# A tenth ring slot paid for with half the DMA scratch, and two gate tiles moved behind the gathers

**Trace summary.** The page is one execution under the profiler, slowest core; times in us unless marked ns, Lnnn a source line. Parts: engine busy times, 40 slices in busy tenths (PEclk is TensorE's granted clock), DMA queues, the critical chain, the costliest instruction groups (busy, mean ns, idle before and its releaser), DMA issues.

```text
span 566.2 us, 7206 instructions; the slowest of 8 cores (558.5 to 566.2 us)
## 1 busy us (share of the span) xinstructions
PE 335.4 (59%) x2642; PEld 203.1 (36%) x2642; DVE 173.0 (31%) x296; ACT 86.5 (15%) x186; POOL 206.9 (37%) x149
## 2 busy tenths in 40 slices
PE   2799999869999998975655000000000456566477
PEld 2777868649888875831012000000000000000022
DVE  0900611140322743100000765776777100000011
ACT  2533234233323322100011000000000000000001
POOL 0884657506214640000000153975499323230000
PEclk9899999898999999996575555555555755555569
DMA  8999999989969999999999999999999999999992
GB/s 230 340 341 338 337 343 320 323 279 333 343 205 328 363 303 308 335 336 344 348 341 309 347 342 343 344 340 311 335 343 347 341 342 336 323 342 346 333 351 102
DMA packets 27348, 182.82 MB, mean 323 GB/s; under 512 B 3313, under 2 KB 3857, under 8 KB 6321
## 3 DMA queue, kind: packets, MB, share of 16 engines
q1 hardware_dynamic: 17810, 114.97, 60.3%
q0 software_dynamic: 9216, 67.11, 35.0%
q10 hardware_dynamic: 288, 0.27, 0.3%
HBM read 182.09 MB, written 0.26 MB: 322 GB/s over the span
## 4 chain that ended last, share of the span: by engine, by line
DMA 52%; PE 31%; DVE 7%; issue 4%; POOL 3%; ACT 3%; DVEq 0%; ACTq 0%; POOLq 0%; SPq 0%
DMA later<-in_u,expert_index 16%; DMA later<-in_v,expert_index 15%; DMA ring<-in_w_k 9%; DMA ring<-in_w_query 9%; PE bank L883 5%; PE bank L1003 5%; PE bank L946 3%; PE bank L942 3%; PE bank L943 3%; PE bank L1027 3%; POOL w_lo L391 2%; DMA gains<-in_gains 2%; DVE later L845 2%; PE bank L1174 1%; DMA ring<-in_w_ki 1%
## 5 line engine op out<-in xcount | busy, mean ns | idle before, releaser
L1174 PE MATMUL bank<-later,work 128*32 128x512 f32 x160 | 36.6, 1015 | 156.7 <-DVE work L850 133.2
L391 POOL TENSOR_TENSOR w_lo<-ring,w_hi 128x512 fp32r<-128x512 f32 (+1 forms) x68 | 89.5, 1336 | 81.3 <-ACT w_hi L425 80.2
L883 PE MATMUL bank<-ring,own_t 128*32 128x512 f32 x448 | 66.9, 719 | 19.2 <-DMA ring<-in_w_query 15.1
L1174 PEld LDWEIGHTS bank<-later,work 128*32 128x32 f32 x160 | 4.8, 140 | 187.9 <-issue 187.9
L368 POOL DMA_INDIRECT later<-in_u,expert_index x20 | 39.2, 1959 | 89.0 <-DVE expert_index L834 65.5
L942 PE MATMUL bank<-x_hi,w_hi 128*128 128x256 f32 x256 | 67.0, 293 | 6.8 <-ACT w_hi L425 3.7
L943 PE MATMUL bank<-x_lo,w_hi 128*128 128x256 f32 x256 | 65.4, 287 | 0.3 <-issue 0.3
L942 PEld LDWEIGHTS bank<-x_hi,w_hi 128*128 128x128 f32 x256 | 50.2, 196 | 9.8 <-issue 9.7
L425 ACT ACTIVATE w_hi<-ring 128x512 fp32r<-128x512 f32 (+1 forms) x68 | 38.7, 611 | 89.2 <-DMA ring<-in_w_k 56.5
L845 DVE SCALAR_TENSOR_TENSOR later<-later,work 128x2048 f32<-128x2048 f32 x20 | 45.9, 2296 | 19.7 <-DMA later<-in_u,expert_index 19.5
L943 PEld LDWEIGHTS bank<-x_lo,w_hi 128*128 128x128 f32 x256 | 50.1, 196 | 0.1
(11 more groups left out here) (205 smaller groups left out, 346.0 us busy)
## 6 DMA issues: line engine op xcount, KB each, us to landing
ring<-in_w_k SPq DMA_DIRECT2D x16, 1024.0 KB, 20.2
ring<-in_w_q SPq DMA_DIRECT2D x16, 1024.0 KB, 20.9
ring<-in_w_query SPq DMA_DIRECT2D x16, 1024.0 KB, 24.2
ring<-in_w_out SPq DMA_DIRECT2D x15, 1024.0 KB, 14.7
ring<-in_w_v SPq DMA_DIRECT2D x10, 1024.0 KB, 18.5
ring<-in_w_gate SPq DMA_DIRECT2D x9, 1024.0 KB, 26.4
ring<-in_w_idx SPq DMA_DIRECT2D x16, 520.0 KB, 13.8
later<-in_w_v SPq DMA_DIRECT2D x5, 1024.0 KB, 13.4
```

The lines of the kernel that those rows point to most:

```text
L391: nc.gpsimd.tensor_tensor(WL[:, u, 0:n], w, WH[:, u, 0:n].bitcast(F32), ALU.subtract).then_inc(lo_ready, 1)
L883: ins = mm(blocks(bank, b), lhsT, w[:, BW * b:BW * (b + 1)], start=first, stop=last)
L1174: ins = mm(blocks(PEERBANK, b), DG[:, g, :], PICKED[pick_slot(n)][:, BW * b:BW * (b + 1)], start=g == 0, stop=g == PICKS - 1)
```

**Old kernel.**

- profiled execution, its own time: 567.84 us
- span of its slowest core: 566.2 us (cores: 558.5 to 566.2)
- TensorE busy: 335.4 us (59%)
- GpSimd busy: 206.9 us (37%)
- VectorE busy: 173.0 us (31%)
- ScalarE busy: 86.5 us (15%)
- DMA: 182.82 MB, mean 323 GB/s
- hardware queue of the weights, share of 16 engines: 60.3%
- software queue of the gathers, share of 16 engines: 35.0%

**Task.**

```python
def reference(...):                                # x (1, 256, 2048) float32, one layer
    proj = rms_norm(h, norm_mix) @ w_in            # q, k, v of both groups, indexer q, k, w
    out_a = chunked_relpos_attention(qa, ka, va, rel_bias)
    out_b = dsa_attention(qb, kb, vb, qi, ki, wi)  # indexer -> top 64 keys
    h = h + concat([out_a, out_b]) @ w_out
    h = h + peer_ffn(rms_norm(h, norm_ffn), peer_query, sub_keys, expert_u, expert_v)
    gate = sigmoid(rms_norm(h, norm_ple) @ ple_gate)
    return h + gate * (p @ ple_proj)

def peer_ffn(x, w_query, sub_keys, expert_u, expert_v):
    # per token and each of 8 heads: the best 16 of 128 x 128 experts
    u_sel, v_sel = expert_u[expert], expert_v[expert]       # gathered rows of 2048 floats
    act = gelu(einsum('btd,bthkd->bthk', x, u_sel))
    return einsum('bthk,bthkd->btd', softmax(sc) * act, v_sel)
```

**Patch.** The ring has ten slots instead of nine. Its 8 KB per partition come from the scratch of the DMA descriptors, whose size is now given as 8192 instead of being left at its default. Nine gate tiles, all of them in the ring, are issued ahead of the gathers. Gates 9 and 10, which had their two places (the `yt` area) loaded ahead of the gathers, keep these places but are now the first two of the late tiles, so LATE has nine tiles; they are issued when 30 of the 32 v rows have been used.

```diff
-RING = 9
+RING = 10
+EARLY = 9
+SCRATCH = 8192
...
-LATE_FROM = 29
+LATE_FROM = 30
...
-LATE = [("gate", k) for k in range(RING + 2, KC)] + [("proj", 0), ("proj", 1)]
-BESIDE = [("v", t) for t in (12, 13, 10, 14, 11, 15)] + [("out", 8), ("gate", RING), ("gate", RING + 1)] + LATE
+LATE = [("gate", k) for k in range(EARLY, KC)] + [("proj", 0), ("proj", 1)]
+BESIDE = [("v", t) for t in (12, 13, 10, 14, 11, 15)] + [("out", 8)] + LATE
...
-    areas += [PICKED[pick_slot(2 * PICKS - SLOTS + j)] for j in range(len(LATE))]
+    areas += [PICKED[pick_slot(2 * PICKS - SLOTS + j)] for j in range(len(LATE) - 2)]
...
-    nc = bass.Bass("TRN2", target_bir_lowering=False)
+    nc = bass.Bass("TRN2", target_bir_lowering=False, dynamic_dma_scratch_size=SCRATCH)
```

**Outcome.** Faster: a run takes 0.69% less time than it did.

The kernel with the change took 564.26 us, the median of 4 runs (563.87 to 564.43), against 568.1 us (4 runs, 567.12 to 569.08): a ratio of 0.9931, 95% interval 0.9913 to 0.995. Timed again beside one of the experiments it had 0.9947 (0.9927 to 0.9967). It is faster, by 3.8 us where 7.3 us were forecast (and by 2.6 us when it was timed again). The profiled execution took 564.43 us; its slowest core has a span of 562.8 us (cores: 556.4 to 562.8).

The account below looks back on a forecast made before the run. Weight and row transfers bound the kernel from 14 to about 554 us; 6.6 us at the end plus 2 to 3 for the slot, less 1.5, was put at 7.3 us gained: 560.6 us, range 556.5 to 565.5.

Parts of the forecast that it names:

- What sets the time: From 14 to about 554 us weight and row transfers bind, about 340 GB/s; gain only where the DMA is idle.
- The tenth slot: Near 160 to 165 us, one more 1 MB tile goes out, kept until the query tiles: 2 to 3 us gained.
- The tail: After the last landing at 554.6 us, product and adds end the span at 559.6 us, 6.6 less than before.
- The landing: End of the weight transfers, put at 554.6 us from the DMA share: 0.92 until 555 us, then 0.03.
- The product: TensorE's last projection product after the last landing, about 1.1 us.
- The end: From the last adds to the end of the kernel, 3.9 us (566.2 - 562.3).
- What was taken off: At the hand-over from gathered rows to late tiles, 1.5 us subtracted from the gain for a thinner queue.
- The v rows: Before the end, two tiles fewer ahead of the gathers bring the v rows forward by 6.3 us; TensorE begins near 530.
- The sigmoid: At the end of the kernel, its time is hidden.
- The rival: Halved scratch makes GpSimd wait before issuing gathers, 0.2 us on each of 64, ending near 573 us; slower 0.08.

Follow-up runs that it names:

- one of the experiments: Nine gate tiles ahead of the gathers, nine late tiles from 30 used v rows, nine slots and old scratch, against the kernel before: 566.39 us, ratio 0.9962.

**Why the prediction was right in its direction and twice too large.**

**What sets the time.** Right: the forecast said that the DMA bounds the kernel from 14 to about 554 us, that the change leaves the bytes as they are, and that it can gain only where the DMA is idle and behind its end. In both traces 182.82 MB move, the packets take 541 us of each engine (the time of all packets divided by 16, mean of the cores: 541.1 before, 541.7 after), and the last weight packet ends at 553.1 us before and 553.3 after. The Trainium skill, "DMA: Bandwidth & Descriptors", Where 436 GB/s comes from, puts the limit of loads from HBM near 358 GB/s for a core; the traces stay a little under it, at 338 GB/s while packets are under way (182.82 MB in 541.1 us before).

**The main cause of the gain** is the move of two gate tiles from ahead of the gathers to behind them. Before, TensorE began its 16 gate and 2 projection tiles only at 544 us, behind the last v row, and was still working through them when the DMA had ended: 9.4 us from the last weight packet to the end of the span. With two tiles fewer ahead, the last gathered row lands 9 us earlier (525.7 against 534.8 us), TensorE catches up with the transfers, and what is left behind the last weights is 6.4 us. This alone, with nine slots and the old scratch, had a ratio of 0.9962 (0.9945 to 0.9978) where the whole change, timed beside it, had 0.9947 (0.9927 to 0.9967). The saved 3.0 us of tail are most of the 3.8 us measured. The late tiles were also issued one used row later, at 30 instead of 29, and no run takes the two apart. The last row came 3.2 us sooner after the one before it than in the kernel before, but TensorE then waited 3.6 us for its last three weight tiles (1.79, 1.23 and 0.55), so that, by an estimate from these rows, a later last row would mostly have been hidden in these waits.

**The tenth slot: the step that failed.** The forecast counted 2 to 3 us for it: one more 1 MB tile goes out while TensorE uses no weight tile (145 to 160 us), and "what is read ahead here is kept until the query tiles". The slot did fill the gap, from 3.5 us idle to 1.0, but the lead was not kept. At 205 us SyncE comes to v tile 13, whose place is the space of the split x, and it can be loaded only when TensorE has used the last key part. With nine slots and with ten, everything ahead of it in the order is out by then, and it is issued at the same time (204.9 and 205.0 us, mean of the cores). So the DMA now runs dry for longer in front of that wait: 4.8 us idle from 200 to 260 us instead of 1.5. Ten slots alone had a ratio of 0.9998 (0.998 to 1.0016). The proof from the other side: the same 8 KB used as a place for v 13 itself, so that this tile need not wait, brought the last weights to 550.9 us and the kernel to 561.68 us, a ratio of 0.9892 (0.9862 to 0.9923), where nine slots with the same late tiles and no such place had 565.1 us beside it.

**The tail: the right mechanism, mis-sized.** The forecast ended the span 5.0 us behind a last landing at 554.6 us: 1.1 us of product and 3.9 us from the adds to the end. Two sizes were off, by 2.15 and by 1.0 us, and they add up.
- The landing. 554.6 was read from a stretch with a DMA share of 0.92 to 555 us and 0.03 behind it; but the 0.03 were the last packets. On that core the last weight packet ended at 555.7 us, which nothing waited for before the change. On the slowest core with the change it ended at 556.3 us, and the product began at 556.75: 1.15 us of misreading, 0.5 between the two traces, and 0.5 from the packet to the product. The Trainium skill, "DMA: Bandwidth & Descriptors", Why a DMA increments its semaphore by 16 and not by 1, says that the engines of a transfer finish independently and only the full count means that all has landed; the trace agrees in that the product waited until 556.75 us, behind the end of the very last packet, while the DMA share from 555 us on was only 0.03.
- The product. It took 1.94 us and the adds began 2.13 us after its start, where 1.05 us had been read from the trace before. There TensorE had worked without a break from 550 to 560 us and had a granted clock of 1.00 (2.4 GHz); now it is busy for 1.99 of the 5 us from 550 us on, waits between tiles, and has 0.50 (1.2 GHz) from 555 to 560 us. The waits and the low clock come together here; no run takes them apart.
- The end, 3.9 us from the adds, was as forecast.

Together 556.75 + 2.13 + 3.9 = 562.8 us, the span, against the 559.6 us that the forecast had ahead of the slot's gain.

**What was taken off.** The forecast subtracted 1.5 us for a thinner queue between the rows and the late tiles. Nothing was added there: the idle from the last gather packet to the last weight packet is 1.3 us, 1.9 before. The forecast's terms were 6.6 us for the end, 2 to 3 for the slot and 1.5 off; that makes 7.1 to 8.1 us, and 7.3 was put down. Without the slot and without the 1.5, and with the 3.2 us that the tail was mis-sized, 6.6 - 3.2 = 3.4 us are left, and the slowest core's span fell by 3.4 us (the time by 3.8). It was luck that the 1.5 us taken off for something that did not happen hid over half of the 2.5 us that the slot did not give.

**The v rows.** Right: the rows were to come at least 6.3 us earlier, and the last row, late by the share that the late tiles took, was to win some of its delay back. The last row was used at 529.25 us instead of 539.09, 3.2 us behind the one before it instead of 6.4. The forecast let the gate tiles begin near 530 us, and that was 4 us too early: they began at 534.29 us, since 5.0 us pass from the start of the last row's product, through the sum and the normalisation, to the first gate tile, as they did before (539.09 to 544.12). It cost nothing, for TensorE caught up with the transfers all the same. The sigmoid is hidden as said: it is done 3.5 us before the last adds (554.49 + 0.84 against 558.88).

**The rival.** That the halved scratch makes the issue of the gathers slower was given a chance of 0.08 and did not show. With nothing but the scratch halved the kernel took 567.72 and 567.97 us, only two times but those of before, and with the halved scratch and the tenth slot, the tiles at the end as before, the ratio is 0.9998. GpSimd had up to ten gathers of 1 MB in flight in all of them.

**What to carry to other kernels.**

In a kernel bound by its transfers, follow a lead in the load order to the next wait that the change does not touch: if that wait opens at the same time and everything ahead of it is loaded anyway, a deeper ring only moves the idle time. Give the memory to the tile that waits there. Behind the gathers, move weights to the end only until TensorE waits for them; from there on the end is the last landing plus one product (here at the low clock), and the landing must be read from the packets or the waits, not from the slice where the DMA share falls.

**What was not expected of the hardware.**

Half the descriptor scratch cost nothing that these runs show, with ten 1 MB gathers in flight and 64 in all: a gather packet took 384 ns with either size. The last few packets ended about a microsecond later than the DMA share suggested: on the slowest core before, 0.92 from 550 to 555 us puts the end near 554.6 us, and the last weight packet ended at 555.7. With the change the last product waited for them.
